# 32x32 transposes on VectorE, routing by logits and a second load queue in the expert stage of a hybrid step

**Profiler page.** One profiled execution on the slowest core, in us unless ns is written; L12 is line 12 of the kernel. 1 busy time (PEld: TensorE's weight loads), 2 busy tenths in 40 slices (PEclk: granted clock), 3 DMA queues, 4 the chain that ended last, 5 costly groups with the idle time before them and its releaser, 6 DMA issues.

```text
span 1542.9 us, 35421 instructions
## 1 busy us (share of the span) xinstructions
PE 1504.9 (98%) x16583; PEld 925.3 (60%) x16583; DVE 403.9 (26%) x665; ACT 329.1 (21%) x544; POOL 27.1 (2%) x43
## 2 busy tenths in 40 slices
PE   6999999999999989999999999999999999999997
PEld 4975898999789779543543543444444444444344
DVE  1464454444764774100000000000000000002022
ACT  2444343334663543300000000000000000000011
POOL 0000000000010010000000000000000000000000
PEclk9999999999999999999999999999999999999999
DMA  9489678665359115899999999999999999999991
GB/s 363 174 303 388 251 277 323 228 237 187 141 203 351 53 50 223 317 415 418 391 417 402 395 417 391 393 417 400 393 416 394 395 415 393 400 405 383 406 415 43
DMA packets 128869, 500.83 MB, mean 325 GB/s; under 512 B 9503, under 2 KB 15822, under 8 KB 104142
## 3 DMA queue, kind: packets, MB, share of 16 engines
q1 hardware_dynamic: 118766, 477.97, 79.2%
q0 software_dynamic: 4560, 16.26, 3.0%
q10 hardware_dynamic: 5392, 4.28, 0.8%
HBM read 485.61 MB, written 12.87 MB: 323 GB/s over the span
## 4 chain that ended last, share of the span: by engine, by line
PE 61%; DVE 1%; ACT 1%; issue 0%; DVEq 0%; ACTq 0%
PE banks L753 59%; PE banks L1282 1%; PE banks L1245 0%; ACT hT L1429 0%; DVE ring L2109 0%; DVE arena L2318 0%; ACT arena L1791 0%; ACT L1706 0%; DVE arena L2282 0%; DVE arena L2146 0%; PE banks L1144 0%; DVE arena L2151 0%; DVE recurrent_out_low L2154 0%; DVE hT L2289 0%; DVEq L133 0%
## 5 line engine op out<-in xcount | busy, mean ns | idle before, releaser
L753 PE MATMUL banks<-pieces,arena 128*32 128x256 f32 (+2 forms) x11520 | 870.9, 465 | 0.0
L753 PEld LDWEIGHTS banks<-pieces,arena 128*32 128x32 f32 x11520 | 372.7, 110 | 487.5 <-issue 371.6
L2254 DVE TENSOR_TENSOR arena<-arena,banks 128x1152 f32<-128x1152 f32 (+1 forms) x16 | 24.9, 1555 | 744.1 <-PE banks L753 702.9
L1730 ACT ACTIVATE arena<-banks 128x1152 f32<-128x1152 f32 (+1 forms) x16 | 20.6, 1290 | 519.6 <-PE banks L753 519.6
L753 PE MATMUL banks<-input_high,dense_high 128*128 128x256 f32 x352 | 100.6, 286 | 0.1
L753 PE MATMUL banks<-input_low,dense_high 128*128 128x256 f32 x352 | 99.6, 283 | 0.0
L753 PE MATMUL banks<-input_high,dense_low 128*128 128x256 f32 x352 | 99.5, 283 | 0.0
L1980 DVE TENSOR_TENSOR dense_low<-ring,dense_high 128x1024 fp32r<-128x1024 f32 x66 | 79.8, 1223 | 16.4 <-ACT dense_high L1531 16.4
L1531 ACT CAST dense_high<-ring 128x1024 fp32r<-128x1024 f32 x66 | 68.8, 1047 | 17.1 <-DMA ring<-in_ffn_w 8.8
L753 PEld LDWEIGHTS banks<-input_high,dense_high 128*128 128x128 f32 x352 | 67.4, 192 | 6.4 <-issue 6.3
L753 PE MATMUL banks<-input_high,ring_rounded 128*128 128x256 f32 (+1 forms) x384 | 68.3, 279 | 0.3 <-DVE latent_query_low L1911 0.3
(11 more groups left out here) (267 smaller groups left out, 1331.8 us busy)
## 6 DMA issues: line engine op xcount, KB each, us to landing
pieces<-in_moe_w SPq DMA_DIRECT2D x240, 1024.0 KB, 10.1
pieces<-in_moe_w SPq DMA_DIRECT2D x128, 768.0 KB, 7.2
ring<-in_w_ada SPq DMA_DIRECT2D x24, 2048.0 KB, 13.0
ring<-in_ffn_w SPq DMA_DIRECT2D x15, 2048.0 KB, 12.4
ring<-in_hg_w_f SPq DMA_DIRECT2D x4, 2048.0 KB, 7.8
expert_rows<-arena POOLq DMA_DIRECT2D x13, 512.0 KB, 10.5
ring<-in_mla_w_o SPq DMA_DIRECT2D x2, 2048.0 KB, 19.6
ring<-in_hg_w_i SPq DMA_DIRECT2D x2, 2048.0 KB, 8.5
```

The lines of the kernel that those rows point to most:

```text
L753: return pe.matmul(o_, lhsT=l, rhs=r, start=start, stop=stop, skip_group_check=True)
L1730: act.activation(e_silu[:, 0:TG * width].rearrange("p (t n) -> p t n", t=TG), gate_place[:, :, 0:width], ACT.Silu).then_inc(esilu, 1)
L2254: dve.tensor_tensor(e_hid[:, 0:TG * width].rearrange("p (t n) -> p t n", t=TG), e_silu[:, 0:TG * width].rearrange("p (t n) -> p t n", t=TG ...
```

**Starting point.**

- time, median of 3 runs: 1546.61 us (1546.2 to 1547.01)
- profiled execution: its time, its span: 1544.73 us, 1542.9 us
- TensorE matmul busy: 1504.9 us (98%)
- VectorE, ScalarE busy: 403.9 us (26%), 329.1 us (21%)
- TensorE's granted clock, mean: 0.998
- matmuls on the expert pieces, 11520 instructions: 870.9 us busy
- first matmul on an expert piece: 631.02 us
- weight pieces, time from issue to landing (median, 1 MB): 10.1 us

**Task.**

```python
def moe_swiglu(h, router, w1, w3, w2):
    probs = jax.nn.softmax((h @ router).astype(F32), axis=-1)
    top_p, top_i = lax.top_k(probs, TOP_K)                     # 2 of 8
    top_p = top_p / jnp.sum(top_p, axis=-1, keepdims=True)
    combine = jnp.sum(jax.nn.one_hot(top_i, N_EXPERTS, dtype=F32) * top_p[..., None], axis=-2)
    out = jnp.zeros_like(h)
    for e in range(N_EXPERTS):
        out = out + combine[..., e:e + 1].astype(h.dtype) * swiglu(h, w1[e], w3[e], w2[e])
    return out
```

**Patch.** VectorE's transpose turns each 32x32 block of its operand in place. With a layout of features over partitions that fits this (feature `p * 8 + i` instead of `128 * i + p`), the hidden values and the gathered tokens are turned by one such instruction each from SBUF to SBUF, with no TensorE transposes and no copies from PSUM. The gather now brings, for each of 128 partitions, one quarter of a token's row for each tile. The top two are taken from the logits, and softmax follows after the slot table has been made. The table of slots is made after the first gate product. The w2 pieces are issued by ScalarE, the others by SyncE, as before.

```diff
+        def load_piece(queue, q, at, e):
...
+            if kind == "w2":
+                dst = dst.unsqueeze(1)
+                src = src[:, lo:lo + width, :].rearrange("e (p i k) n -> e p i (k n)", p=P, k=2)[:, :, i]
+            else:
+                dst = dst[:, 0:width].unsqueeze(1)
+                src = src.rearrange("e (p b) n -> e p b n", p=P)[:, :, i, lo:lo + width]
...
-                    rows = bass.ds(e * E_FF + lo + 256 * i, 256)
-                    src = a["moe_w2"][0].rearrange("e f n -> (e f) n")[rows, :]
-                    src = src.rearrange("(p k) n -> p k n" if width == 2048 else "(k p) n -> p k n", p=P)
...
-                    src = a["moe_" + kind][0, bass.ds(e, 1), P * i:P * i + P, lo:lo + width].rearrange("e p n -> p e n")
...
             for q in range(RAW, NPC * NE):
-                sp.wait_ge(used, q - RAW + 1)
-                load_piece(q, pieces[q], pieces[q][1] // NSB)
+                if pieces[q][0] != "w2":
+                    sp.wait_ge(used, q - RAW + 1)
+                    load_piece(sp, q, pieces[q], pieces[q][1] // NSB)
...
-                pool.indirect_dma_start(gathered, None, h_rows[:, :],
-                                        bass.IndirectOffsetOnAxis(ap=token_of[:, it:it + 1], axis=0)).then_inc(gathered_in, 16)
+                for t in range(TG):
+                    at = (it // NE * TG + t) * NE + it % NE
+                    pool.indirect_dma_start(gathered[:, 256 * t:256 * t + 256], None, h_rows.rearrange("t (q n) -> (t q) n", q=4),
+                                            bass.IndirectOffsetOnAxis(ap=token_of[:, at:at + 1], axis=0)).then_inc(gathered_in, 16)
...
             def slot_tokens(at):
-                for m in range(2 * G):
-                    last = mm(bank[7][:, at:at + NE], onehot[:, m // 2, m % 2, :], oh_token[:, m, :], m == 0, m == 2 * G - 1)
+
+                for t in range(TG):
+                    for m in range(2 * G):
+                        last = mm(bank[7][:, at + NE * t:at + NE * t + NE], wide_onehot[:, m, t, :], oh_token[:, m, :], m == 0, m == 2 * G - 1)
...
-            for n in range(1, N_ALL):
+            for n in range(N_ALL):
                 before, it = n - 1, (n - 1) // NSB
-                gate(n, range(TURN_AFTER))
-                pe.wait_ge(ehid, n)
-                turn_hidden(before)
-                if before % NSB == 0:
-                    pe.wait_ge(y_taken, it + 1)
-                    if it < NE - 1:
-                        pe.wait_ge(gathered_in, 16 * it + 16)
-                        turn_gathered((6, 7))
-                gate(n, range(TURN_AFTER, DC))
-                pe.wait_ge(ehT_taken, n)
-                if n < N_ALL - 1:
+                if n % NSB == 0:
+                    pe.wait_ge(he_ready, 2 + n // NSB)
+                gate(n, range(DC))
+                if n == 0:
+                    pe.wait_ge(token_ready, 2)
+                    mm(bank[7][:, 48:56], ones[:, :], chosen[:, 0, :], True, False)
+                    mm(bank[7][:, 48:56], ones[:, :], chosen[:, 1, :], False, True)
+                    slot_tokens(TABLE_AT).then_inc(rank_ready, 1)
+                if n:
+                    pe.wait_ge(ehT_taken, n)
+                if n and n < N_ALL - 1:
                     if before % NSB == 0:
-                        pe.wait_ge(he_ready, 2 * it + 4)
+                        pe.wait_ge(y_taken, it + 1)
                     downs(before, range(HALVES[before % NSB][1] // 256), hidT)
                 up(n)
...
             for n in range(N_ALL):
                 it = n // NSB
-                if n % NSB and it < NE - 1:
-                    for half in range(2):
-                        take_tokens(2 * it + 3 + half, half, bank[6 + half], (it + 1) % 2)
                 act.wait_ge(used, pieces_end("w1", n))
...
                     store_expert(it - 1, it + 1)
+                for i in range(HALVES[n % NSB][1] // 256):
+                    q = first_piece["w2", n] + i
+                    act.wait_ge(used, q - RAW + 1)
+                    load_piece(act, q, pieces[q], it)
...
-            then(dve.tensor_reduce(small[:, :, 0:1], lg, AX.X, ALU.max))
-            dve.tensor_scalar(small[:, :, 1:2], small[:, :, 0:1], -1.0, None, ALU.mult).then_inc(lg_max, 1)
-            dve.wait_ge(lg_exp, 1)
-            then(dve.reciprocal(small[:, :, 3:4], small[:, :, 2:3]))
-            then(dve.tensor_tensor(pr, pr, small[:, :, 3:4].broadcast_to([P, G, NE]), ALU.mult))
             for g in range(G):
-                then(dve.max(top[:, g, :], pr[:, g, :]))
-                then(dve.max_index(idx[:, g, :], top[:, g, :], pr[:, g, :]))
+                last = dve.max(top[:, g, :], lg[:, g, :])
+            then(last)
+            for g in range(G):
+                last = dve.max_index(idx[:, g, :], top[:, g, :], lg[:, g, :])
...
-            def take_hidden(n, dst):
+            def turn_hidden(n, dst):
 
                 width = HALVES[n % NSB][1] // 4
-                dve.tensor_copy(dst[:, 0:TG * width].rearrange("p (t n) -> p t n", t=TG), up_place[:, :, 0:width]).then_inc(ehT_taken, 1)
+                dve.transpose(dst[:, 0:TG * width].rearrange("p (t m r) -> p t m r", t=TG, r=32),
+                              e_hid[:, 0:TG * width].rearrange("p (t r m) -> p t m r", t=TG, r=32)).then_inc(ehT_taken, 1)
+
+            def turn_tokens(buffer):
+
+                dve.transpose(heT[:, buffer, :, 0:CAP].rearrange("p b (t r) -> p t b r", t=TG),
+                              gathered[:, 0:TG * 256].rearrange("p (t r b) -> p t b r", t=TG, r=32)).then_inc(he_ready, 1)
```

More of the change, by code:

```diff
@@ L47 @@
 NSB = len(HALVES)
+TABLE_AT = 64
 N_ALL = NSB * NE
@@ L110, in constants @@
     put("iota", np.broadcast_to(t, (P, P)))
+    put("quarter", np.arange(P)[:, None] // 32)
     put("token", np.arange(P)[:, None] + P * np.arange(G)[None, :])
@@ L272, in hybrid_step @@
         e_hid, o = cut(o, (TG * 512,))
+        wide_onehot = e_hid.rearrange("p (m t n) -> p m t n", m=2 * G, t=TG)
         onehot, o = cut(o, (G, 2, P))
@@ L287, in hybrid_step @@
         idx = sb("idx", [P, G, NE], U32)
-        token_of, o = cut(o, (ROUNDS * NE + 1,))
+        token_of, o = cut(o, (ROUNDS * NE * TG + 1,))
         slot_of, o = cut(o, (2, 2 * G))
@@ L296, in hybrid_step @@
         gate_rows = xT[:, :, :].rearrange("p a b -> p (a b)").rearrange("p (g n) -> p g n", g=G)
-        e0_onehot = hidT[:, 0:G * P].rearrange("p (g n) -> p g n", g=G)
+        e0_onehot = hidT[:, 0:G * CAP].rearrange("p (g n) -> p g n", g=G)
         y_rows = h_tok
@@ L402, in hybrid_step @@
         esilu, ehid = sem("expert_silu"), sem("expert_hidden")
-        ehT, ehT_taken = sem("hidden_transposed"), sem("hidden_taken")
+        ehT_taken = sem("hidden_turned")
         he_ready = sem("expert_tokens_ready")
@@ L606, in hybrid_step @@
         block = ctx.enter_context(nc.Block())
+        def load_piece(queue, q, at, e):
+            kind, n, i = at
+            lo, width = HALVES[n % NSB]
+            dst = piece_at(q)
+            src = a["moe_" + kind][0, bass.ds(e, 1)]
+            if kind == "w2":
[4 more added lines that the diff above has]
+                src = src.rearrange("e (p b) n -> e p b n", p=P)[:, :, i, lo:lo + width]
+            src = src.rearrange("e p n -> p e n")
+            queue.dma_start(dst, src).then_inc(piece_landed[q % RAW], 16)
         @block.sync
@@ L624, in _ @@
                 sp.dma_start(slot(n, src.shape[1], src.shape[2]), src).then_inc(landed[n % RING], 16)
[L626 to L631, removed]
-                    rows = bass.ds(e * E_FF + lo + 256 * i, 256)
-                    src = a["moe_w2"][0].rearrange("e f n -> (e f) n")[rows, :]
-                    src = src.rearrange("(p k) n -> p k n" if width == 2048 else "(k p) n -> p k n", p=P)
-                    dst = dst.rearrange("p (k n) -> p k n", k=2)
-                else:
-                    dst = dst[:, 0:width].unsqueeze(1)
-                    src = a["moe_" + kind][0, bass.ds(e, 1), P * i:P * i + P, lo:lo + width].rearrange("e p n -> p e n")
-                sp.dma_start(dst, src).then_inc(piece_landed[q % RAW], 16)
             sp.wait_ge(g_ready, 4)
             for q in range(2):
-                load_piece(q, pieces[q], 0)
+                load_piece(sp, q, pieces[q], 0)
             sp.wait_ge(ro_done, 8)
             for q in range(2, 6):
-                load_piece(q, pieces[q], 0)
+                load_piece(sp, q, pieces[q], 0)
             sp.wait_ge(wo_ready, 6)
             for q in range(6, 10):
-                load_piece(q, pieces[q], 0)
+                load_piece(sp, q, pieces[q], 0)
             sp.wait_ge(wo_ready, 8)
             for q in range(10, RAW):
-                load_piece(q, pieces[q], 0)
+                load_piece(sp, q, pieces[q], 0)
             for q in range(RAW, NPC * NE):
-                sp.wait_ge(used, q - RAW + 1)
-                load_piece(q, pieces[q], pieces[q][1] // NSB)
+                if pieces[q][0] != "w2":
```

(134 more changed lines are left out.)

16 lines of the change are left out of this document (3 added, 13 removed).

**Predicted.** TensorE was taken to bound the expert stage: 1546.6 us, less 35 for transposes leaving its queue, less 1 for routing, plus 2 for weight loads, about 1512 us, between 1503 and 1530.

**Effect.** The edit saved 1.5% of the run time.

The changed kernel takes 1524.34 us (median of 3 runs, 1521.52 to 1525.6) against 1546.61 us. The ratio is 0.9853 with a 95% interval from 0.983 to 0.9875: faster, by 22.3 us. The profiled execution took 1521.52 us, with a span of 1519.7 us; beside the 1542.9 us of before that is 23.2 us to find in the two traces.

What follows compares the result with a forecast made beforehand.

Steps and rivals of the forecast that it cites:

- the danger that the prediction named: Weight loads in the expert stage: rate falls from 400 to about 370 GB/s, TensorE starves, about 1560 us; slower given 0.07.
- The turns: TensorE's transposes of hidden values and gathered tokens, eight experts: about 2.5 us per first half, 2 per second, some 35 gained.
- the break: Pause in TensorE's weight loads after a first half, 666.30 to 669.28 us, read as about 2.5 us of transposes.
- The routing: Logits to ranks without softmax, about 2.5 us saved; slot table moved, costing 2 us again; counted as 1 us gained.
- The slot table behind the first gate product: Table of slots moved behind expert 0's first gate product, costing 2 us again, with twelve weight blocks for four.
- the loads: Weight pieces in the expert stage: 408 GB/s asked plus some 8; small deficit covered by lead, 2 us taken off the gain.
- The strongest way to the other side: Pieces read far-apart rows, down uses a second queue: 370 GB/s, 346 MB in 935 us, about 1560 us; slower 0.07.
- VectorE's transposes hide: Expert stage: even at several times the replaced copy's length, they hide behind the next gate product of over 15 us.

**Why the range held the time, and why the gain was two thirds of the forecast.**

The main cause of the 22.3 us is what the prediction took it to be: TensorE bounds the expert stage, and the transposes were on its queue. With 224 unread transposes added to the changed kernel at their old places, and nothing else undone, it took 1552.33 us, 28.0 us more than without them and more than the kernel before. The time was forecast at 1512 us, between 1503 and 1530; it was 1524.34. That the range held it is in part luck: the danger that the prediction named was the loads, which cost nothing, and the slack went to a loss around the first expert that it had not seen. Point by point:

- The turns were put at 35 us, 2.5 us after a first half and 2 after a second. The mechanism is right, the term is too large: by the times between the instructions that follow the products (ScalarE's silu behind a gate product, VectorE's multiplication behind an up product) they cost 2.13 and 1.78 us, and from the first multiplication to the end the traces differ by 30.1 us. The slip is in the reading of the break. The forecast took the pause in TensorE's weight loads, 2.55 us beyond their rhythm after a first half, but the row at which they come back has eight loads in it where a step has four: the loads had one step of 0.43 us to catch up on, which the products never missed, and 2.55 less 0.43 is the 2.12 us that the products show. A break is measured at what comes out of the products, not at the loads that run ahead of them.
- The routing (logits in place of softmax ahead of the ranks, the slot table moved) was put at 1 us gained. This is the step that failed. Its chain did shrink as forecast, from 4.27 to 2.05 us between logits and ranks. But the prediction costed what the diff takes out and moves, and passed over what the new order of features does to the pick of expert 0's tokens, 32 matmuls with one-hot matrices: their weight loads read every eighth float and take 241 ns for 114. That is 4.1 us (7.94 us for 3.81 with neighbouring floats), all on the path, and it made the way from the logits to the first matmul on a piece 1.2 us longer than before. Behind it TensorE's granted clock fell from 1.00 to 0.50, its lower level, and the first gate product took 17.89 us for 15.69. With expert 0 alone put back into the old order, both went, and the kernel took 1516.45 us.
- The slot table behind the first gate product was put at 2 us. The stretch that has it grew by 5.1: about 3.5 us are the table and its gaps, and 1.6 us are the clock, which fell again behind it. With 128 columns streamed for each of its loads in place of 8, the clock stayed and the stretch lost 1.6 us. With the stride gone as well, the whole way from the logits to the first multiplication took 42.75 us, against 42.19 before the change: even so the routing gained nothing.
- For the loads 2 us were taken off. They cost nothing: both kernels need 36.26 us from a silu to the next multiplication in one half and 36.20 in the other, to 0.01 us, while the rate went from 397 to 414 GB/s.
- The strongest way to the other side was that rows eight apart (64 KB apart for the second halves' down pieces) and the second queue would bring the rate to 370 GB/s and the time to 1560 us. The rate stayed at 414 GB/s with them, TensorE waited for no piece, and with the down pieces put back on the first queue the kernel took 1522.66 us. So the queue doesn't move the time; the order of the rows was put back for expert 0 alone, and that it costs nothing elsewhere rests on the wait that isn't there. The price was also added up too low: 352 MB less fourteen pieces of 0.79 MB are 341 MB, 922 us at 370 GB/s; begun at 634 us, where the loads set in again in the kernel before, and with the some 36 us that it has behind its last piece, that is an estimate of 1590 us.
- That VectorE's transposes hide was right: 2.27 and 2.79 us for a half, and 1.57 for the gathered tokens, over before the gate product beside them, which takes 15.4 us or more.

Summed, the two errors that matter are 5 us in the turns and some 9.5 us at the first expert (1 forecast as gain, 8.5 lost); the 2 us for the loads and 1.5 us of the clock in a stage ahead, which helped the profiled execution, stand against them. That takes the forecast gain of 34.6 us to about 23.6, and the spans differ by 23.2.

What stays open: without the stride the pick is shorter as a whole, and each of its loads takes less time; which of the two kept the clock is not told apart. The table was not tried at its old place ahead of the first gate product.

**What to carry to other kernels.**

Where one engine is busy from end to end and another waits for it most of the time, work that either can do belongs on the second, even at nearly twice the length: here VectorE's transposes of 2.27 and 1.57 us replaced 2.13 us of TensorE's time and cost nothing. Before such a change, follow the new layout to every reader, the one-time ones too: one strided operand in 32 loads and two falls of the clock took back 8 of the 30 us that the transposes had freed (6.3 came back with the stride undone, 1.6 with the wider table). And read the price of a break from what follows the products on both sides of it, not from the queue that runs ahead.

**What the runs showed of the hardware.**

- The time of a load of 128x128 float32 weights depended on the stride of what it read: in the pick of expert 0's tokens 241 ns with every eighth float (32 bytes apart), and 114 ns with neighbouring floats, with nothing else changed in these 32 loads. The kernel before has loads with every other float too, in its turns after second halves: 12 in 1.52 us, 127 ns each. Its turns after first halves read neighbours, 9 in 0.97 us, 108 ns each; so do the 12 transposes that were added to the changed kernel in one run, in 1.29 us, 108 ns each. The rows of twelve, before and added:

```profile
724.88 1.52 PEld L1282 LDWEIGHTS banks<-cst,arena 128*128 128x128 f32 x12 [0.62 <-issue]
...
734.74 1.29 PEld L1311 LDWEIGHTS banks<-cst,arena 128*128 128x128 f32 x12 [0.62 <-issue]
```

The Trainium skill, "SBUF — State Buffer", section "Door 1: The DMA port swizzle", says that SBUF is read in lines of 16 bytes and that an access pays when it crosses to a new one, so that four floats of stride are free. The traces agree on the stride of eight; on the stride of two they show 19 ns more, so it wasn't free here.

- The granted clock fell from 1.00 to 0.50 twice in the changed kernel, each time behind a stretch in which TensorE was counted busy for 4.00 of 4.00 us (622 to 626 us and 648 to 652 us). Ahead of the first fall it did 32 matmuls of 96 columns with a weight load of 241 ns each, ahead of the second 24 of 8 columns with a load of 114 ns each (and four more like them). The same 32 matmuls with loads of 114 ns, and the same 24 with 128 columns each, were followed by no fall.
- VectorE's transpose of 32x32 blocks in float32 took 2.27 us for 1152 and 2.79 us for 1536 elements per partition, against 1.36 and 1.76 us for a copy out of PSUM of the same size.
